# Expert weight products issued as two halves of 256 columns

### What does this kernel compute?

```python
def expert_block(args):
    xb, e = args
    h = xb @ w_gate_up[e] + b_gate_up[e]
    gate = jnp.minimum(h[:, 0::2], SWIGLU_LIMIT)
    up = jnp.clip(h[:, 1::2], -SWIGLU_LIMIT, SWIGLU_LIMIT)
    glu = gate * jax.nn.sigmoid(gate * SWIGLU_ALPHA)
    return ((up + 1.0) * glu) @ w_down[e] + b_down[e]
```

### Which lines change?

Every product of `products` except the one that starts a bank is issued as two products, on columns 0 to 255 and 256 to 511 of the bank and of the weight tile. The order of the three terms is also another one: high x low now comes ahead of low x high.

```diff
             def products(bank, high, low, wh, wl, stop, start=False):
 
-                mm(bank, high, wh, start=start, stop=False)
-                mm(bank, low, wh, start=False, stop=False)
-                return mm(bank, high, wl, start=False, stop=stop)
+                left, right = slice(0, 256), slice(256, 512)
+                if start:
+                    mm(bank, high, wh, start=True, stop=False)
+                else:
+                    mm(bank[:, left], high, wh[:, left], start=False, stop=False)
+                    mm(bank[:, right], high, wh[:, right], start=False, stop=False)
+                mm(bank[:, left], high, wl[:, left], start=False, stop=False)
+                mm(bank[:, right], high, wl[:, right], start=False, stop=False)
+                mm(bank[:, left], low, wh[:, left], start=False, stop=False)
+                return mm(bank[:, right], low, wh[:, right], start=False, stop=stop)
```

### What did one profiled run look like?

One profiled execution on the slowest core, in us unless ns is written; L12 is line 12 of the kernel. 1 busy time (PEld: TensorE's weight loads), 2 busy tenths in 40 slices (PEclk: granted clock), 3 DMA queues, 4 the chain that ended last, 5 costly groups with the idle time before them and its releaser, 6 DMA issues.

```text
span 1427.3 us, 18390 instructions
## 1 busy us (share of the span) xinstructions
PE 1404.2 (98%) x6675; PEld 1021.3 (72%) x6675; DVE 1185.9 (83%) x1081; ACT 991.8 (69%) x954; POOL 399.0 (28%) x231
## 2 busy tenths in 40 slices
PE   9999999999999999999999999999999999999995
PEld 6876754777777777777777777777777777777773
DVE  3164455899999999999999999999999999999996
ACT  3134422777777777777777777777777777777774
POOL 2012121443555664222222222222222222222203
PEclk9999999899999999999999999999999999999998
DMA  9640065599999999999999999999999999999984
GB/s 367 206 152 16 35 229 217 193 382 355 375 383 372 362 358 353 369 379 384 372 376 367 365 374 358 372 368 366 368 372 366 379 365 362 374 368 372 367 302 147
DMA packets 52260, 461.94 MB, mean 324 GB/s; under 512 B 11369, under 2 KB 15435, under 8 KB 26489
## 3 DMA queue, kind: packets, MB, share of 16 engines
q1 hardware_dynamic: 39641, 437.77, 79.3%
q0 software_dynamic: 10624, 20.42, 6.6%
q10 hardware_dynamic: 1936, 2.99, 0.7%
HBM read 447.41 MB, written 24.31 MB: 331 GB/s over the span
## 4 chain that ended last, share of the span: by engine, by line
PE 94%; DVE 2%; DMA 1%; issue 1%; POOL 1%; ACT 1%; POOLq 0%; SPq 0%; DVEq 0%; ACTq 0%
PE psum L2270 25%; PE psum L2271 25%; PE psum L2272 24%; PE psum L1879 7%; PE psum L2040 4%; PE psum L2283 2%; PE psum L2254 2%; PE psum L2265 2%; PE psum L1849 1%; DMA ring<-in_w_mem_kv 1%; POOL small L761 0%; ACT ring L836 0%; DMA area<-hn_tbl,idx_i 0%; PE psum L1950 0%; PE psum L1974 0%
## 5 line engine op out<-in xcount | busy, mean ns | idle before, releaser
L1608 DVE TENSOR_TENSOR low<-raw,high 128x2048 fp32r<-128x2048 f32 x384 | 865.4, 2284 | 43.3 <-ACT high L1026 42.4
L1026 ACT CAST high<-raw 128x2048 fp32r<-128x2048 f32 x384 | 725.1, 1913 | 91.3 <-PE psum L2272 88.6
L2270 PE MATMUL psum<-high,area_r 128*104 128x512 f32 x1536 | 610.4, 397 | 0.9 <-DVE area_r L1677 0.9
L2271 PE MATMUL psum<-high,area_r 128*104 128x512 f32 x1536 | 603.3, 393 | 0.0
L2272 PE MATMUL psum<-low,area_r 128*104 128x512 f32 x1536 | 602.6, 392 | 0.0
L2272 PEld LDWEIGHTS psum<-low,area_r 128*104 128x104 f32 x1536 | 257.6, 168 | 97.1
L2270 PEld LDWEIGHTS psum<-high,area_r 128*104 128x104 f32 x1536 | 257.8, 168 | 91.7 <-DVE area_r L1677 1.3
L2271 PEld LDWEIGHTS psum<-high,area_r 128*104 128x104 f32 x1536 | 258.2, 168 | 90.3
L679 POOL DMA_INDIRECT area<-hn_tbl,idx_i x32 | 158.4, 4949 | 95.0 <-DVE idx_i L1575 72.3
L644 POOL CAST pick_r<-area 64x104 fp32r (+1 forms) x33 | 30.4, 921 | 460.8 <-PE psum L2272 460.6
L692 POOL DMA_INDIRECT y_tbl<-area,idx_i x31 | 61.7, 1991 | 222.4 <-ACT area L1036 199.7
(11 more groups left out here) (261 smaller groups left out, 901.7 us busy)
## 6 DMA issues: line engine op xcount, KB each, us to landing
raw<-in_w_gate_up SPq DMA_DIRECT2D x128, 2048.0 KB, 10.8
raw<-in_w_down SPq DMA_DIRECT2D x64, 2048.0 KB, 10.4
ring<-in_w_in SPq DMA_DIRECT2D x7, 1024.0 KB, 21.1
area<-in_w_out SPq DMA_DIRECT2D x1, 4096.0 KB, 30.4
ring<-in_w_mem_kv SPq DMA_DIRECT2D x2, 1024.0 KB, 9.4
area<-in_x_prompt SPq DMA_DIRECT2D x4, 512.0 KB, 11.7
ring<-in_mem_kT SPq DMA_DIRECT2D x1, 2048.0 KB, 10.1
ring<-in_cache_mem_v SPq DMA_DIRECT2D x1, 2048.0 KB, 8.3
```

The costliest lines, as they stand in the source:

```text
L1026: nc.scalar.copy(high_w(i), raw_w(t)).then_inc(sem("w_high"), 1)
L1608: v.tensor_tensor(low_w(t), raw_w(t), high_w(i), ALU.subtract).then_inc(sem("w_low"), 1)
L2270: mm(bank, high, wh, start=start, stop=False)
L2271: mm(bank, low, wh, start=False, stop=False)
```

### What were the times without the change?

| what | value |
| --- | --- |
| time, median of 3 runs | 1429.21 us (1427.97 to 1429.27) |
| span of the profiled execution | 1427.3 us |
| TensorE busy, products | 1404.2 us (98%), 6675 instructions |
| TensorE busy, weight loads | 1021.3 us (72%), 6675 instructions |
| VectorE busy | 1185.9 us (83%) |
| ScalarE busy | 991.8 us (69%) |
| DMA | 461.94 MB, mean 324 GB/s |
| chain that ended last | TensorE 94%, of it 74% in the three lines of `products` |

### What was predicted before the run?

The prediction took TensorE to bound the expert loop, with the DMA close behind. It added 80 us for split products to 1,429 us, about 1,509, and stated 1,507 us, range 1,427 to 1,545.

### Did it help?

New time over old: 1.0325, so slower.

The changed kernel takes 1476.26 us (median of 4 runs, 1474.50 to 1477.88), against 1429.24 us before in the same comparison: a ratio of 1.0325, 95% interval 1.0308 to 1.0341. It is slower by 47 us. The profiled execution spans 1473.6 us, 46.3 us more than that of before.

A forecast was written before the change was run, and what follows sets the result against it.

The forecast's parts named there:

- TensorE bounds the loop: Expert loop: TensorE busy 100 of 100 us, VectorE 92, ScalarE 79, DMA 0.98 of the time; added TensorE time moves the end.
- An additional weight load stays hidden: Each half's own load, 104 columns, adds no time, as transposes loading 128 are at most 114 ns apart; otherwise nears 1,550 us.
- The order of the three terms changes nothing: Weight-tile products: putting the low part last changes no wait, since both parts of a tile are waited for together.
- I take the 17 to 18 ns over as fixed per product: TensorE products: 231 ns against 213 ideal; the excess is paid per product, so a half costs 124 ns, a pair 248.
- the strongest way to the other side: TensorE products: the 17 ns grow with columns, two halves cost 231 ns, kernel stays at 1,429 us; within 0.2% had chance 0.21.
- a term of 80 us: Expert loop on TensorE: 4,544 split products at 17.5 ns each, added on top of 1,429 us.

### Why the forecast had the direction right and the mechanism half wrong

The loss of 47 us has two causes of nearly equal size, and both come from the nearly doubled number of TensorE's products. About 25 us come from the restarts of TensorE's loop over the experts. With split products its body of four experts is so long that its instructions are fetched anew in each round (twelve packets of 16 KB on the DMA queue q8, which the profile lists as one of instructions; in the kernel before none moved from the first restart on), and at each of the four restarts TensorE stands still for 4.0 to 4.7 us and then runs 3 to 7 us at half clock. With the body cut to two experts and all products still split, the kernel took 1451.3 us instead of 1476.3, and behind the first round of the loop no packet of that queue moved. The other 21.8 us are the price of 4,544 additional products, 4.8 ns each: that is what this shorter loop still takes beyond the 1429.5 us of the kernel before.

Point by point:

- TensorE bounds the loop, so its time is added to the end: right. Between the restarts it is busy for 100 of 100 us before and after.
- An additional weight load stays hidden: right. Halves follow each other every 117.5 ns, although a load is under way for 98.9 of 100 us.
- The order of the three terms changes nothing: right. With the order alone changed the kernel took 1428.6 us against 1429.5, a ratio of 0.9999 (0.9990 to 1.0009).
- The step that failed: "I take the 17 to 18 ns over as fixed per product", the excess of a whole product of 231 ns over 512 columns at 2.4 GHz. It gave 80 us. The chip shows 21.8 us. Two halves of 117.5 ns make 235 ns. Taken as a fixed part and a part per column, these two sizes leave only about 4 ns of the excess fixed (4.8 by the time); the other 13 or so grow with the columns, at 231 - 117.5 = 113.5 ns for 256 columns, or 0.443 ns a column instead of 0.417. What stood there as the strongest way to the other side, that the excess grows with the columns, is by far the larger part of the truth.
- The step that was missing: the length of the loop body. Nothing in the forecast stood for the 25 us at the restarts. A loop of ten experts with whole products shows that this is no matter of the split: the kernel with it took 1434.8 us, 5.3 us more than the kernel before, with a gap of 3.5 us at its only restart.
- The forecast of 1,507 us (its sum gave 1,509) was 31 us high. Its range of 1,427 to 1,545 us held the time, but that is in part luck: a term of 80 us that measured 21.8 and one of 25 us that was left out partly made up for each other.

The products and weight loads of a body can be counted from the code and the groups; waits and branches come on top. An expert has 286 products with the split (46 x 6 + 2 x 5) and 144 without, 16 transposes and 4 bias products, each with a weight load. That makes 2,448 products and loads for four split experts, 3,280 for ten whole ones, 1,312 for four whole ones and 1,224 for two split ones. The first two bodies were fetched anew in each further round, the last two were not. The Trainium skill, page "Runtime: NRT & Kernel Launch", section "Instruction fetch mechanics", gives TensorE a store of 2048 instructions that is refilled in blocks of 16 KiB, and says that a taken branch to a target outside forces a fetch before execution goes on. The traces agree with both: 2048 lies between the longest body that came round unfetched (1,312) and the shortest that was fetched anew (2,448), and the packets have 16 KB. Where the same section speaks of a window of two blocks, the trace of the kernel before differs: its body of at least 1,312 instructions is more than five blocks of 256, and from its first restart on it came round with no packet at all.

For the price of a product in a stream the page "TensorE: Matmul & The Clock Gate", section "Wait — 56ns, not 53.3ns?", of the Trainium skill names N / 2.4 GHz plus about 2.5 ns. An estimate by it would be 4,544 x 2.5 ns = 11 us for the split; the runs here show 21.8 us, and the measurement decides.

### What carries over to other kernels?

Where TensorE is full, splitting a product in two cost only its fixed part, here 4.8 ns, while the weight load stayed hidden under the half; take that part from two sizes of product and not from the distance to the ideal rate. Before multiplying the instructions in the body of a hardware loop, count them, and look in the DMA queues for instruction packets inside the loop: here they appeared with the change, each restart waited, and a shorter body took the wait away. A gap at a restart also had a second price behind it, the stretch at half clock, about half as large as the gap again.

### What did the runs show of the hardware?

- TensorE came round a loop body of 1,312 matmuls and weight loads, or of 1,224, without a packet of the instruction queue q8 behind the first round and without a gap, and stopped for 3.5 to 4.7 us at each restart of a body of 2,448 or 3,280. In each of these five gaps one packet of 16 KB moved. Why the wait takes that long, with the DMA engines busy for 0.98 of the first gap, was not tried.
- Behind gaps of this length the granted clock went to the lower of its two levels for 3 to 7 us. There a product of 256 columns took 213 ns and one of 512 columns 426 ns: 0.83 ns a column, and no fixed part to be seen.
- A float32r product of 128 x 104 by 512 columns took 230 to 231 ns and one of 256 columns 117.5 ns, at granted clock 1.00: 0.443 ns a column and about 4 ns per product. Why a column takes more than a cycle at 2.4 GHz was not tried.
